# First stages of a decoder layer reordered on eight cores: key tiles turned under the memory keys, x staged and copied by class

**Profiler page.** The page is one execution under the profiler, slowest core; times in us unless marked ns, Lnnn a source line. Parts: engine busy times, 40 slices in busy tenths (PEclk is TensorE's granted clock), DMA queues, the critical chain, the costliest instruction groups (busy, mean ns, idle before and its releaser), DMA issues.

```text
span 763.3 us, 12114 instructions; the slowest of 8 cores (754.3 to 763.3 us)
## 1 busy us (share of the span) xinstructions
PE 706.9 (93%) x5069; PEld 654.1 (86%) x5069; DVE 352.5 (46%) x680; ACT 218.0 (29%) x453; POOL 181.7 (24%) x109
## 2 busy tenths in 40 slices
PE   5897689999969998999999999999999999999996
PEld 5886689988969987898888888889999979999995
DVE  1255533123352235666656739445122232567775
ACT  3224233033534522221221222212210223334333
POOL 2403138000004651024007006000000000644442
PEclk9899779999989999999999999999999999999999
DMA  7938455101039612103012010300699998899960
GB/s 232 307 113 268 139 189 198 56 0 56 1 100 289 220 55 97 56 1 111 7 50 111 1 56 1 111 28 28 193 289 329 313 336 291 291 285 322 317 236 27
DMA packets 34919, 116.60 MB, mean 153 GB/s; under 512 B 3873, under 2 KB 7586, under 8 KB 34354
## 3 DMA queue, kind: packets, MB, share of 16 engines
q1 hardware_dynamic: 34002, 112.42, 44.8%
q10 hardware_dynamic: 864, 3.41, 1.2%
HBM read 113.20 MB, written 2.62 MB: 152 GB/s over the span
## 4 chain that ended last, share of the span: by engine, by line
PE 76%; DVE 9%; DMA 5%; issue 3%; SPq 3%; ACT 2%; POOL 2%; DVEq 0%; POOLq 0%; ACTq 0%
PE ps L1209 14%; PE ps L789 7%; PE ps L771 5%; PE ps L864 5%; PE ps L773 5%; PE ps L772 5%; PE ps L866 5%; PE ps L865 5%; PE ps L941 4%; PE ps L1004 3%; PE ps L803 3%; PE ps L899 2%; DMA raw<-w_stream 2%; DMA tail_raw<-w_stream 2%; PE ps L1020 2%
## 5 line engine op out<-in xcount | busy, mean ns | idle before, releaser
L709 POOL TENSOR_TENSOR w_lo<-raw,w_hi 128x1024 fp32r<-128x1024 f32 x40 | 97.5, 2446 | 166.2 <-ACT w_hi L1888 164.7
L1209 PEld LDWEIGHTS ps<-xg,tail_raw 128*128 128x128 f32 x832 | 96.3, 190 | 1.4
L1209 PE MATMUL ps<-xg,tail_raw 128*128 128x130 f32 x832 | 97.2, 275 | 0.0
L864 PE MATMUL ps<-w_hi,h_hi 128*128 128x256 f32 x256 | 74.8, 292 | 0.7
L865 PE MATMUL ps<-w_lo,h_hi 128*128 128x256 f32 x256 | 73.1, 285 | 0.0
L866 PE MATMUL ps<-w_hi,h_lo 128*128 128x256 f32 x256 | 73.0, 285 | 0.0
L771 PE MATMUL ps<-h_hi,w_hi 128*128 128x512 f32 (+1 forms) x192 | 72.3, 376 | 0.4 <-POOL w_lo L709 0.2
L789 PE MATMUL ps<-h_own,raw 128*128 128x130 f32 x576 | 70.5, 281 | 0.3 <-DVE gates L1723 0.3
L789 PEld LDWEIGHTS ps<-h_own,raw 128*128 128x128 f32 x576 | 69.1, 196 | 1.1 <-issue 0.5
L773 PE MATMUL ps<-h_hi,w_lo 128*128 128x512 f32 (+1 forms) x192 | 68.2, 355 | 0.0
L772 PE MATMUL ps<-h_lo,w_hi 128*128 128x512 f32 (+1 forms) x192 | 68.1, 355 | 0.0
(11 more groups left out here) (287 smaller groups left out, 1335.1 us busy)
## 6 DMA issues: line engine op xcount, KB each, us to landing
tail_raw<-w_stream SPq DMA_DIRECT2D x102, 512.0 KB, 8.0
raw<-w_stream SPq DMA_DIRECT2D x92, 512.0 KB, 5.9
x_raw<-x SPq DMA_DIRECT2D x8, 512.0 KB, 10.1
attn<-mem SPq DMA_DIRECT2D x2, 512.0 KB, 11.3
mem_keys<-attn ACTq DMA_DIRECT2D x1, 1024.0 KB, 7.1
mem_values<-attn ACTq DMA_DIRECT2D x1, 1024.0 KB, 3.8
mk<-mem_keys SPq DMA_DIRECT2D x1, 1024.0 KB, 21.6
mv<-mem_values SPq DMA_DIRECT2D x1, 1024.0 KB, 12.6
```

What stands on the lines that cost most here:

```text
L709: pool.tensor_tensor(lo, raw_tile(n), hi.bitcast(F32), ALU.subtract).then_inc(w_ready, 1)
L864: pe.matmul(out_ap, hi[:, k, tokens], w_hi[:, place, k, :], start=(k == 0), stop=False)
L1209: last = pe.matmul(ps[:, pair_bank(key), j * Q:(j + 1) * Q], raw_tile(n)[:, k, :], source[:, k, :], start=(k == 0), stop=(k == NK - 1))
```

**Timings so far.**

| | before |
|---|---|
| median of 3 runs | 767.66 us (765.57 to 778.5) |
| profiled execution | 765.07 us |
| its span, slowest core | 763.3 us (cores 754.3 to 763.3) |
| TensorE busy (PE) | 706.9 us, 93% |
| weight loads (PEld) | 654.1 us, 86% |
| VectorE (DVE) | 352.5 us, 46% |
| ScalarE (ACT) | 218.0 us, 29% |
| GpSimd (POOL) | 181.7 us, 24% |
| DMA | 116.60 MB, mean 153 GB/s |

**Reference program.**

```python
def rmsnorm(x, g):
    x32 = x.astype(jnp.float32)
    y = x32 * lax.rsqrt(jnp.mean(x32 * x32, axis=-1, keepdims=True) + EPS)
    return (y * g.astype(jnp.float32)).astype(x.dtype)
...
DIL_GROUPS = ((128, 1), (512, 4), (2048, 16))      # window, dilation; 4 heads x 128 each
...
    h = rmsnorm(x, mix_norm_g[l])
    proj = h @ w_in[l]
    dq, dk, dv, sq, sk, sv, gcols = jnp.split(proj, SPLIT_POINTS, axis=-1)
    o_dil = dilated_mixer(sq.reshape(B, S, G, DIL_HEADS, DIL_HD),
                          sk.reshape(B, S, G, DIL_HEADS, DIL_HD),
                          sv.reshape(B, S, G, DIL_HEADS, DIL_HD))
...
    mn = rmsnorm(mem, mem_norm_g[l])
    mk, mv = jnp.split(mn @ w_ckv[l], 2, axis=-1)
```

**Patch.** The list EARLY, the order of the weight stream and what lies beneath each item are made anew.

- The key tiles are turned before the first query projection and as steps within the memory keys' projections. They go through other PSUM banks than before, and ScalarE copies them out in VectorE's place.
- The squares of the own tokens and of the memory are first added over the eight k tiles by VectorE, so that TensorE sums one tile and not eight. The memory's squares are made by GpSimd. The own tokens' x comes by ScalarE's DMA queue, in two halves.
- x comes into three rows that are used in turn (a load waits for the sum of the row three before). ScalarE copies each row, sorted by class, to x_cls, which lies where x_raw lies, and then squares it in place. The scores (L941) and the turned tokens (L803) read x_cls. The roots by class are made from rstd_x by eight small matmuls (`x_class`), and `x_sums` has 8 columns in place of 16.
- After the last turned token x is loaded a second time, in its own order, to x_raw, for h_hi and h_lo.
- VectorE makes one h_lo row after each value projection, not all eight ahead of them.
- The 14 small loads of the bias tables (and the slopes) are issued three at a time after weight tiles 13 to 17, not all after tile 22.

```diff
-    order = [("q", 2, h) for h in range(DIL_H)] + [("mk", 0), ("mk", 1), ("kt", 2, 0), ("kt", 2, 1), ("mk", 2), ("kt", 2, 2), ("kt", 2, 3),
-             ("mk", 3), ("q", 1, 0), ("q", 1, 1), ("mk", 4), ("q", 1, 2), ("q", 1, 3), ("mk", 5), ("kt", 1, 0), ("kt", 1, 1), ("mk", 6),
-             ("kt", 1, 2), ("kt", 1, 3), ("mk", 7)] + [("mv", i) for i in range(8)]
+    order = [("kt", 2, 0), ("kt", 2, 1)] + [("q", 2, h) for h in range(DIL_H)] + [("mk", 0), ("mk", 1), ("kt", 2, 2), ("kt", 2, 3), ("mk", 2),
+             ("q", 1, 0), ("q", 1, 1), ("mk", 3), ("q", 1, 2), ("q", 1, 3), ("mk", 4), ("kt", 1, 0), ("kt", 1, 1), ("mk", 5),
+             ("kt", 1, 2), ("kt", 1, 3), ("mk", 6), ("mk", 7)] + [("mv", i) for i in range(8)]
...
-EARLY = ([("q", 2, h) for h in range(DIL_H)] + [("mk", 0), ("mk", 1), ("kt", 2, 0), ("mk", 2), ("qp", 2, 0), ("kt", 2, 1), ("mk", 3),
-         ("qp", 2, 1), ("q", 1, 0), ("q", 1, 1), ("mk", 4), ("q", 1, 2), ("q", 1, 3), ("mk", 5), ("kt", 1, 0), ("mk", 6), ("qp", 1, 0),
-         ("kt", 1, 1), ("mk", 7), ("qp", 1, 1), ("x_sums",), ("mv", 0), ("mv", 1)])
+EARLY = [("q", 2, 0), ("q", 2, 1), ("qp", 2, 0), ("q", 2, 2), ("q", 2, 3), ("mk", 0), ("mk", 1), ("qp", 2, 1), ("mk", 2),
+         ("q", 1, 0), ("q", 1, 1), ("mk", 3), ("q", 1, 2), ("q", 1, 3), ("mk", 4), ("qp", 1, 0), ("mk", 5), ("qp", 1, 1),
+         ("mk", 6), ("mk", 7), ("x_sums",), ("mv", 0), ("mv", 1)]
+
+KT_UNDER = {("mk", 1): (2, 1), ("mk", 4): (1, 0), ("mk", 5): (1, 1)}
 LATE_VALUES = [("mv", 2), ("mv", 3)]
 
-X_UNDER = {("q", 1, 0): 0, ("q", 1, 1): 1, ("mk", 4): 2, ("q", 1, 2): 3, ("q", 1, 3): 4, ("mk", 5): 5, ("mk", 6): 6, ("mk", 7): 7}
-X_AFTER = {8: 0, 10: 1, 12: 2, 14: 3, 16: 4, 18: 5, 20: 6, 21: 7}
+X_UNDER = {("mk", 2): 0, ("q", 1, 0): 1, ("q", 1, 1): 2, ("mk", 3): 3, ("q", 1, 3): 4, ("mk", 4): 5, ("mk", 5): 6, ("mk", 6): 7}
+X_AFTER = {9: 0, 10: 1, 11: 2, 15: 3, 16: 4, 17: 5, 19: 6, 20: 7}
+X_AGAIN = RAW + TILE["wv", 2, 0] - 1
+TABLES_AFTER = range(13, 19)
 X_SPREAD = ("mv", 0)
 
-ROUND_UNDER = {("mk", 0): (2,), ("mk", 2): (3,), ("q", 1, 0): (4,), ("mk", 4): (5,), ("q", 1, 3): (6,), ("mk", 6): (7,), ("mk", 7): (8, 9),
-               ("x_sums",): (10, 11), ("mv", 0): (12, 13), ("mv", 1): (14, 15)}
+ROUND_UNDER = {("mk", 0): (1,), ("q", 1, 0): (3,), ("q", 1, 2): (4,), ("mk", 6): (8, 9), ("x_sums",): (10, 11), ("mv", 1): (12, 13)}
+ROUND_AFTER = {("mk", 1): (2,), ("mk", 4): (5,), ("mk", 5): (6, 7), ("mv", 1): (14, 15)}
 ACT_ROUNDS = 24
 
 TURN_BLOCK = 32
@@ -200,19 +204,22 @@
             project(("mv", v, j))
         done[TILE["mv", 2 * v]] = done[TILE["mv", 2 * v + 1]] = len(fill)
 
+    for key in kt_keys(2, 0):
...
+    project(("x_class",))
...
+        _, _, x_cls = phase(("gap9", [P, h_at - PAD]), ("gap10", [P, NK * 4 * QP_R]), ("x_cls", [P, NK, NB, P]))
...
+        x_stage, acc_x = [rstd_x[:, :]] + [view(8 * S + i * S, S) for i in range(2)], view(10 * S, S)
...
         def by_act(i):
 
-            return i < ACT_ROUNDS
+            return 0 < i < ACT_ROUNDS
...
             def load_x(k):
+                if k == 1:
+                    sp.wait_ge(mem_ss, 1)
+                if k >= 3:
+                    sp.wait_ge(x_acc, k - 2)
+                sp.dma_start(x_stage[k % 3], x[k]).then_inc(x_in[k], 16)
+
+            def load_x_again(k):
+                if k == 0:
+                    sp.wait_ge(tb_full, TURN[token_key(2 * NB - 1)] + 1)
                 sp.dma_start(x_raw[:, k, :], x[k]).then_inc(x_in[k], 16)
 
             def load_mem(i):
                 k = slice(i * NK // 2, (i + 1) * NK // 2)
                 sp.dma_start(mem_x[:, k, :], mem[k].rearrange("k p m -> p k m")).then_inc(mem_in[i], 16)
 
-            sp.dma_start(h_own[:, :, :], x[:, :, POS_Q:S].rearrange("k p t -> p k t")).then_inc(first_own_in, 16)
+            sp.dma_start(idn[:, :], ident).then_inc(idn_in, 16)
...
+                if n == X_AGAIN:
+                    for k in range(NK):
+                        load_x_again(k)
+                if n in TABLES_AFTER:
+                    for _ in range(3):
+                        if tables:
+                            load_table(tables.pop(0))
...
             root(own_rt, first_own_ms, 1, first_own_root)
-            root(mem_rt, mem_ms, 1, mem_root)
+            for i in range(2):
+                k = slice(4 * i, 4 * i + 4)
+                pool.wait_ge(mem_in[i], 16)
+                pool.tensor_tensor(mem_sqs[:, k, :], mem_x[:, k, :], mem_x[:, k, :], ALU.mult).then_inc(mem_sq, 1)
             for i in range(len(SPLIT_TILES)):
                 split(i)
+                if i == 1:
+                    root(mem_rt, mem_ms, 1, mem_root)
                 if i == 9:
-                    root(x_rts, pj_free, FILL["x_sums",] + 1, x_root)
...
-            pe.wait_ge(const_ok, 5)
-
             def mem_sums():
-                pe.wait_ge(mem_sq, 1)
-                token_sums(7, [mem_sqs[:, k, :] for k in range(NK)], (0, P), P).then_inc(mem_ss, 1)
+                pe.wait_ge(mem_added, 3)
+                pe.wait_ge(qp_free_act, 3)
+                token_sums(SC + 1, [mem_sqs[:, 0, :]], (0, P), P).then_inc(mem_ss, 1)
 
             def own_first_sums():
-                pe.wait_ge(first_own_sq, 1)
-                token_sums(SC, [own_sqs[:, k, :] for k in range(NK)], Q_TILES, Q_TILE).then_inc(first_own_ss, 1)
+                pe.wait_ge(const_ok, 5)
+                pe.wait_ge(own_added, 3)
+                token_sums(SC, [own_sqs[:, 0, :]], Q_TILES, Q_TILE).then_inc(first_own_ss, 1)
 
             def mem_rows_spread():
                 pe.wait_ge(mem_root, 1)
+                pe.wait_ge(qp_free_dve, 3)
                 for j in range(2):
-                    last = spread(6, mem_rt[:, j:j + 1], j * P, P)
+                    last = spread(SC, mem_rt[:, j:j + 1], j * P, P)
                 last.then_inc(mem_spread, 1)
 
             def own_rows_spread():
-                pe.wait_ge(idn_in, 16)
                 pe.wait_ge(first_own_root, 1)
                 for t, first in enumerate(Q_TILES):
                     last = spread(SC + 1, own_rt[:, t:t + 1], first, Q_TILE)
@@ -844,9 +885,16 @@
                 key = ("x_sums",)
                 pe.wait_ge(x_acc, NK)
                 wait_bank(key)
-                for c in range(2 * NB):
-                    tokens = acc_x[:, c * P:(c + 1) * P] if c < NB else acc_x[:, c - NB::NB]
-                    last = pe.matmul(ps[:, FILL[key] % 2, c:c + 1], tokens, ones[:, 0:1], start=True, stop=True)
+                for c in range(NB):
+                    last = pe.matmul(ps[:, FILL[key] % 2, c:c + 1], acc_x[:, c * P:(c + 1) * P], ones[:, 0:1], start=True, stop=True)
+                last.then_inc(pj_ready, 1)
+
...
+            def x_class():
+                key = ("x_class",)
+                pe.wait_ge(tb_free, TURN["x_spread", 1] + 1)
+                wait_bank(key)
+                for c in range(NB):
+                    last = pe.matmul(ps[:, FILL[key] % 2, c:c + 1], rstd_x[0:1, c::NB], ones[0:1, 0:1], start=True, stop=True)
                 last.then_inc(pj_ready, 1)
 
...
-            def turn_keys(g, pair):
-
-                for key in kt_keys(g, pair):
-                    tile, half = raw_tile(TILE["kt", g, key[2]]), key[3]
-                    pe.wait_ge(*loaded(TILE["kt", g, key[2]]))
-                    wait_bank(key)
-                    for i in range(4):
-                        last = pe.transpose(ps[:, FILL[key] % 2, i * P:(i + 1) * P], tile[:, 4 * half + i, :], idn[:, :])
-                    last.then_inc(pj_ready, 1)
+            def turn_key(key):
+
+                n = TILE[key[0:3]]
+                pe.wait_ge(*loaded(n))
+                turn(key, [raw_tile(n)[:, 4 * key[3] + i, :] for i in range(4)])
 
             def absorb(g, pair):
 
-                pe.wait_ge(pj_free, FILL["kt", g, 2 * pair + 1, 1] + 1)
+                pe.wait_ge(pj_free, FILL["q", g, 2 * pair + 1] + 1)
+                pe.wait_ge(tb_free, TURN["kt", g, 2 * pair + 1, 1] + 1)
+                if pair:
+                    pe.wait_ge(mem_ms, 1)
+                    pe.wait_ge(mem_rows, 1)
                 for k in range(NK):
                     no = qp_no(g, pair, k)
                     if no >= 4:
@@ -901,17 +949,22 @@
                                          start=True, stop=True)
                     last.then_inc(qp_full, 1)
 
-            own_first_sums()
+            first_turns = kt_keys(2, 0)
+            pe.wait_ge(idn_in, 16)
+            for key in first_turns[0:2]:
+                turn_key(key)
             for item in EARLY:
                 if item[0] == "mk":
-                    if item[1] == 0:
-                        pe.wait_ge(mem_lo, NK)
-                    project(item, item, MEM, lambda k: mn_hi[:, k, :], lambda k: mn_lo[:, k, :])
+                    steps = []
+                    if item in KT_UNDER:
+                        steps = [lambda key=key: turn_key(key) for key in kt_keys(*KT_UNDER[item])]
```

(164 more changed lines are left out.)

40 lines of the change are left out of this document (21 added, 19 removed).

**Effect.** Faster: a run takes 2.8% less time than it did.

The changed kernel takes a ratio of 0.9716 of the kernel before (95% interval 0.9649 to 0.9784), about 22 us less. The rows of the changed kernel are from core 6 (span 738.6 us).

What follows compares the result with a forecast made beforehand. TensorE was taken to set the pace where the change acts, busy for most of the first 260 us. The terms -9.3 - 6.3 - 2.7 + 1.8 - 8 - 9 + 4 gave about -29.5 us: 738 us, range 725 to 752.

Steps and rivals of the forecast that it cites:

- The h_lo rows: Between weighted sum and value projections: VectorE's eight rows (9.57 us), with TensorE idle 8.7 us, interleaved beside TensorE's work, -8 us.
- The second load of x: 4 MB loaded while the DMA engines are nearly idle (share 0.18), so nothing was charged for it.
- Less work on TensorE for the sums of squares and x_sums: Before the scores: two sums of squares shrink from 32 matmuls each to four, -6.3 us; x_sums halves, -2.7 us.
- Idle time of the first stages: TensorE before 120 us: turning key tiles beneath the memory keys and spreading table loads remove 9 us of idle time.
- the 4 us set aside for the fuller ScalarE and the queue: Given back for ScalarE's key-tile and strided row copies, GpSimd's memory squares, and x loads holding weights behind them: +4 us.
- The scores: Score stage: -7.5 us, from contiguous x_cls at the weighted sum's 21.40 us instead of 30.65 (-9.3), less 1.8 for class matmuls.
- The class matmuls: Small matmuls added by the change, priced at 0.11 us each, giving back about 1.8 us.

**Why the prediction was right in sign and too large in size.**

The main cause of the measured outcome is the end of a block of VectorE work. Before, eight h_lo rows (9.57 us) stood between the weighted sum of x and the value projections; with one row after each projection that stretch went from 26.2 to 16.5 us. Put back alone into the changed kernel, the block lengthened the stretch to 26.6 us and the kernel by 10.1 us; the interleaving alone in the kernel before took 10.6 us off. That is near half of the 22 us. The rest is some 9.4 us in the stages before the scores and 3.4 in the scores.

The prediction said faster by 29.5 us, to 738 us with a range of 725 to 752. The ratio of 0.9716 (0.9649 to 0.9784) makes some 746 us of the 767.66 before. That lies in the range because the range was wide; of the first stages the mechanism was wrong, not only the size.

- **The h_lo rows: -8 us forecast, -9.7 measured.** The step was right. The second load of x, forecast as free, ran beside the weighted sum, which took no longer than before; the kernel without it was no more than some 1 us shorter in the stages behind.
- **Less work on TensorE for the sums of squares and x_sums, the sums of x's squares for each token: -9.0 us forecast.** The size was about right: the sums of squares went from 7.2 us to about 1, and x_sums from 5.5 us to between 1.9 and 2.9 on four cores. TensorE was busy for 99.3 us before the first score and for 87.8 in the changed kernel (medians), with a change of the clock in those figures too.
- **Idle time of the first stages: -9 us forecast, none measured.** The median over the cores was 25.1 us before and 27.4 after. This step failed, and with it the 4 us set aside for the fuller ScalarE and the queue. In the first 20 us the idle time even grew, from between 6.2 and 9.2 us to more than 11, as TensorE now waits 7.3 and 3.9 us (core 6) for the first weight tiles; that did not change with x loaded straight. With x loaded straight and no copies the idle time was 20.7 us, so the new order alone is worth some 4 to 6 us of it and not 9.

  The scores of that kernel still started at 102.9 us, 21.2 earlier than before (18 were forecast without the 4), because TensorE's busy time was also lower, 81.9 us, at a granted clock of 0.97 against 0.90; the forecast had no term for the clock.

  But ScalarE's eight sorted copies, at 2.16 us, put back alone, moved the start from 102.9 to 114.2 us, and the changed kernel starts its scores at 114.7. The waits of the load queue on the three rows, put back alone, moved it by 3.5. So the 4 us term measured 11.8, about half as waits of TensorE and half as matmuls at a lower clock (0.92 against 0.97).

  On core 6 ScalarE was busy for only 63.6 of the 118.1 us, and still held TensorE: it takes its work in the order of its queue, and behind its copies stand the squares whose sums VectorE makes before it takes the banks that TensorE needs, and the rounded weight tiles. The key tiles that ScalarE now copies and GpSimd's squares of the memory were in all these kernels, so what they cost is open.
- **The scores: -7.5 us forecast, -3.4 measured.** The stride in the scores was priced rightly: the weight load went from 336 ns to 190 at full clock, and 128 matmul instructions at the rate of the weighted sum would be 21.4 us. The class matmuls, the eight small ones that bring the roots of x's norm into the order of the classes, were not: their 16 instructions took 3.89 us, 0.24 each, not 1.8 us in all at 0.11. The 0.11 is of one-column matmuls whose weights lie side by side. The class matmuls take theirs from rstd_x with a stride of eight, and a weight load took 329 ns. The kernel before shows both prices in its x_sums (core 7): 16 instructions with weights side by side had loads of 192 ns, and the 16 behind them, with the stride of eight, 334 ns at the same full clock and about 0.23 us each. So the change took the stride out of x_sums and put it back in the class matmuls. Behind them the granted clock fell from full to the lower level for some 3 us (longer on one of four cores), and the 128 instructions of the scores took 23.3 us in place of 21.4.

  Of the stride the Trainium skill says in "SBUF — State Buffer", section "Door 1: The DMA port swizzle", that fp32 elements up to four apart are read at full rate, as SBUF has lines of 16 bytes, and that each step to a new line costs. Here the stride is eight, and the trace agrees for both readers: 336 against 190 ns for a weight load, 2.16 against 1.05 us for a copy on ScalarE.

Did the sorting pay? Between kernels that make a copy of each row, yes: sorted rows cost 4.2 us more before the scores and save 8.3 in them. Against no copy at all, no: x straight from the load, read with the stride, ended 4.9 us sooner (median spans 733.6 and 738.5 us). Of the kernels run, the one with x straight, the new order and the interleaved h_lo rows had the shortest span.

**What to carry to other kernels.**

An engine that is busy for half of a stretch can still hold the one that is busy for three quarters: when work is moved to it, look in the order of its queue for what the bottleneck takes from it there, and price the move at the whole added time until a run shows less. Price a gather where it is made as well as where it is saved; here 17 us of strided copies bought 9 us in the scores, and eight small matmuls that kept the stride cost twice what was priced. And an independent block of vector work in front of a stretch of matmuls is best handed out between them, one piece to each, when their results are needed only at the end.

**What the runs showed of the hardware.**

- The eight class matmuls (16 instructions of one column in a row, 3.89 us) count as busy time, but behind them the granted clock fell to its lower level (1.2 GHz of 2.4) and came back, on all four cores read. Busy time by stretch of core 7 of the changed kernel, where they run from 116.9 to 120.8 us:

```profile
118.00:122.00 4.00, 4.00 (x19) 3.98 (x20) 3.34 (x6) 0.20 (x1) 3.23 (x2) 0.98 1.02 401
122.00:126.00 4.00, 4.00 (x16) 4.00 (x16) 0.62 (x2) 0.00 (x0) 0.00 (x0) 0.59 0.93 250
126.00:130.00 4.00, 4.00 (x26) 4.00 (x26) 0.00 (x0) 0.00 (x0) 0.00 (x0) 1.00 0.02 6
```

  In the scores of the kernel before, without them, the clock was 1.00 on the cores read. There it fell earlier, in the one-column matmuls of x_sums: on core 6 they run from 102.2 to 107.7 us, and the clock was 1.00 from 102 to 104 us and 0.50 from 105 to 110. That these matmuls are the reason was not tried by a run of its own.

- A weight load of f32 with a stride of eight took 334 to 336 ns both at full clock and at the lower one (x_sums of the kernel before, core 7, at 109 and at 111 us). At full clock one with elements side by side took 190 to 192.

- VectorE's eight mn_lo instructions, with two inputs in SBUF, have a mean of 1052 ns on core 6 of the changed kernel and 479 before. The mean hides that most are as fast as before: the median is 474 ns, and two took 2576 and 2600 ns. Each of these two ended just behind a GpSimd instruction that makes w_lo and lasts 2.4 to 2.7 us; before, GpSimd stood idle at that time. The Trainium skill, "SBUF — State Buffer", section "Who interferes with whom", says that a VectorE instruction with two SBUF inputs contends with a GpSimd instruction that reads SBUF. The trace agrees. The longest of the eight took 1.0 to 2.6 us on the four cores; what that is worth was not measured.
